# Shifted copies as four transfers a chunk, an earlier convolution and earlier LayerNorm sums in a two-layer decoder trunk

## The chip, the cores and the metric

The kernel runs on the eight cores of one Trainium2 chip. Every core computes its own part of the batch (one prompt sequence and 16 sample sequences) with the same program, and the cores exchange nothing. The time is the device time of the slowest core, in microseconds (us). On a core, PE (TensorE) multiplies matrices, ACT (ScalarE), DVE (VectorE) and POOL (GpSimd) do the elementwise work, and SP (SyncE), ACT and POOL issue DMA transfers.

## The reference

Two layers, each of two sub-layers with RMSNorm ahead. Cut to what the change touches:

```python
z = rmsnorm(x, norm1_g) @ w_in                    # D=1024 -> 5D
za, zg, zp, gate_a, gate_b = split(z)
a = za * sigmoid(zg)
a, new_conv = causal_dwconv(a, prev_conv, conv_dw)        # depthwise, 31 taps back in time
a = layernorm(a + conv_b, ln_g, ln_b)                     # over the 1024 channels of one token
a = silu(a) @ w_conv_out
p = multiscale_pool(zp, prev_pool, pos0); p = group_linear(p, w_pool) * pool_scale
x = x + (sigmoid(gate_a) * a + sigmoid(gate_b) * p) @ w_out
x = x + (gelu(g) * v) @ w_down                            # v, g: width-3 dwconv of rmsnorm(x) @ w_up
```

## The kernel before, in words

Channels lie on partitions, in 8 chunks of 128; tokens lie along the row. A core's 2192 tokens are done in two groups, one after the other, each through both layers. Group 0 has 1020 tokens in two tiles of 510 (the two-tile group). Group 1 has 1172 in tiles of 510, 510 and 152; the last holds 24 prompt tokens and the 128 sample tokens (the three-tile group). So four stages, (group, layer), follow one another, and each stage runs through: the projections of the convolution branch and pooling branch, the gate units, the merge units, the output projection, the up and the down projection. The order of the instructions on each engine is written out by hand.

**Projection chunks.** For chunks c = 2 to 7 PE does za and zg of chunk c for each tile, then `ln_sums(c - 3)`, then `conv(c - 2)`, then one chunk of zp. DVE multiplies za by the sigmoid of zg into `aext` (L1075, signal `glu`). SP then makes the shifted copies of chunk c (`shifted`, L716): the row tile `shift[c % 2]` has 128 partitions and four slices q, and slice q takes the 32 channels 32q to 32q+31, copied to four groups of 32 partitions, each copy one token further back; so one matmul (L542, K = 128, 32 output columns) takes four taps of 32 channels. That is 16 transfers of 32 rows a chunk, each row one run of 2100 bytes (two-tile group) or 3364 bytes (three-tile group). For chunks 0 and 1 SP issues slices 0 and 1 and POOL slices 2 and 3. SP waits for `conv(c - 2)` before it overwrites `shift[c % 2]`. `matrices` (L1028) builds the taps' diagonal blocks from a mask that DVE casts from an identity matrix.

**Gate units.** After chunk 7 come `conv(6)`, `ln_sums(5)` and the `mix_units`: 16 (two tiles) or 24 (three tiles) units u, each of 8 matmuls gb and 2 matmuls wp. `ln_sums(6)` stands behind unit 1, `conv(7)` behind unit 2, `ln_sums(7)` behind unit 4. PE's results go to six PSUM banks in turn; wp's bank comes free when DVE has made `pm` from it (L1261), in pairs of units, behind the odd one.

**LayerNorm.** `ln_sums` (L559, L564) adds up the mean and the mean square over the channels in banks 6 and 7. In `ln_work`, called after every unit, `STAT_HOOKS` says at which units ACT copies the mean and squares it (L865, L866) and DVE subtracts (L1225), and at which ACT takes Ln and Exp (L872, L875) and DVE forms minus mean times rstd (L1231). SP spreads the rows of rstd and of that product from 32 partitions to all 128 (L1520, 128 rows a transfer, tile `lnab`). `APPLY_HOOKS` says after which unit each of the 8 chunks of each tile is normalized: two operations on DVE (L1247, L1250), then Silu on ACT (L885). DVE works in order, so its first normalization holds up all `pm` behind it until `lnab` has landed. The merge units count on from the gate units (unit 16 or 24 is the first); each does wco, which needs all eight normalized chunks of its tile, and, two ahead, a gate projection ga.

**Weights.** POOL loads weights ahead into six slots (L1385). Its loads for chunks 4 and on wait for both shifted copies of chunks 0 and 1, its loads for the merge units for `lnab`.

## Time and profile before

| | |
|---|---|
| median of 3 runs | 2126.47 us (2126.22 to 2126.73) |
| the profiled execution | 2125.16 us |
| its span on the slowest core, core 6 | 2124.1 us |
| spans of the eight cores | 2118.5 to 2124.1 us |
| PE busy / weight load | 97% / 48% |
| DVE, ACT, POOL busy | 60%, 42%, 20% |
| mean granted TensorE clock of core 6 | 0.988 of full |

The profile is one execution on the slowest core. Busy shares are means over stages; matmuls are pipelined, so a busy PE can still run at half clock. `[4.44 <-DVE pm L1261]` behind an instruction is the engine's idle time ahead of it and what ended it. PEclk 1.00 is 2.4 GHz and 0.50 is 1.2 GHz, averaged over a stretch.

### The profile page before, as it was taken

How to read it: one execution, taken by the hardware profiler on the slowest of the kernel's cores; microseconds unless marked ns; L12 is line 12 of the kernel's file. 1: busy time of each engine (PE TensorE's matmuls, PEld its weight loads, DVE VectorE, ACT ScalarE, POOL GpSimd, SP SyncE). 2: the span in 40 equal slices, each digit the busy share in tenths (PEclk: the TensorE clock that was granted, in tenths of full speed). 3: DMA queues.
4: the chain of work that ended last, by engine and by line, in shares of the span. 5: the costliest groups of instructions: out<-in, count | busy, mean ns of one | idle time of the engine just before them, and what ended most of it. 6: DMA issues, size and time to landing. Idle time of an engine off the chain costs nothing.

```text
span 2124.1 us, 39758 instructions; the slowest of 8 cores (2118.5 to 2124.1 us)
## 1 busy us (share of the span) xinstructions
PE 2057.5 (97%) x13352; PEld 1014.7 (48%) x13352; DVE 1265.8 (60%) x2355; ACT 887.2 (42%) x1837; POOL 426.7 (20%) x596
## 2 busy tenths in 40 slices
PE   6999999999999999999998999999999999999997
PEld 2444444444444444444554555555545545555553
DVE  4647487714637487733755658884157475788813
ACT  3344255512344255442345236663133542466612
POOL 1100034402000034402000004442020000144410
PEclk9999999999999999999999999999999999999998
DMA  7745544445745534457887434434378545263345
GB/s 159 165 97 90 86 72 73 77 72 101 152 97 102 88 66 80 82 134 143 213 184 168 76 60 83 74 67 78 58 144 187 111 95 80 42 109 67 58 78 100
DMA packets 83749, 215.92 MB, mean 102 GB/s; under 512 B 16640, under 2 KB 34816, under 8 KB 83200
## 3 DMA queue, kind: packets, MB, share of 16 engines
q0 software_dynamic: 41504, 139.31, 39.0%
q1 hardware_dynamic: 37696, 65.72, 12.2%
q10 hardware_dynamic: 4352, 8.36, 1.3%
q8 instruction: 112, 1.84, 0.4%
q14 instruction: 85, 0.70, 0.1%
HBM read 284.79 MB, written 16.78 MB: 142 GB/s over the span
## 4 chain that ended last, share of the span: by engine, by line
PE 87%; DMA 4%; DVE 4%; issue 2%; ACT 1%; SPq 1%; DVEq 0%; POOL 0%; ACTq 0%; POOLq 0%
PE bank L466 33%; PE bank L646 31%; PE bank L689 14%; PE bank L542 5%; PE bank L502 2%; PE bank L455 2%; DMA wslot<-w_in 1%; DVE h L998 1%; DMA shift<-aext 1%; DMA lnab<-lns 1%; SPq L716 1%; DMA x<-tokens 1%; PE bank L559 0%; DVE pm L1261 0%; DVE wsum L1247 0%
## 5 line engine op out<-in xcount | busy, mean ns | idle before, releaser
L646 PE MATMUL bank<-h,wslot 128*128 128x512 bf16 x2816 | 615.6, 379 | 0.0
L466 PE MATMUL bank<-h,wslot 128*128 128x510 bf16 (+1 forms) x2976 | 586.9, 350 | 2.8 <-DVE pm L1261 2.0
L646 PEld LDWEIGHTS bank<-h,wslot 128*128 128x128 bf16 x2816 | 274.2, 98 | 323.5
L466 PEld LDWEIGHTS bank<-h,wslot 128*128 128x128 bf16 x2976 | 269.2, 98 | 294.9 <-issue 24.0
L1312 DVE SCALAR_TENSOR_TENSOR accg<-bank,fw,accg 128x510 f32<-128x510 f32 (+1 forms) x440 | 294.2, 669 | 101.5 <-ACT accg L948 101.3
L689 PE MATMUL bank<-act,wslot 128*128 128x510 bf16 (+1 forms) x1760 | 339.6, 348 | 0.0
L1399 POOL TENSOR_TENSOR act<-acc,gl 128x510 bf16<-128x510 f32 (+1 forms) x220 | 246.4, 1120 | 397.4 <-ACT gl L928 353.1
L1312 DVE SCALAR_TENSOR_TENSOR acc<-bank,fw,acc 128x510 f32<-128x510 f32 (+1 forms) x440 | 293.3, 667 | 11.3 <-ACT acc L948 11.0
L732 ACT ACTIVATE sq<-x 128x510 bf16<-128x510 f32 (+1 forms) x181 | 99.4, 561 | 352.0 <-DVE x L1334 252.4
L761 ACT ACTIVATE sg<-bank 128x510 f32<-128x510 f32 (+1 forms) x240 | 125.9, 531 | 281.7 <-PE bank L466 225.4
L689 PEld LDWEIGHTS bank<-act,wslot 128*128 128x128 bf16 x1760 | 160.7, 98 | 159.7
L1334 DVE TENSOR_TENSOR x<-bank,x 128x510 f32<-128x510 f32 (+1 forms) x80 | 49.0, 615 | 252.0 <-PE bank L689 252.0
L948 ACT ACTIVATE accg<-bank,fw 128x510 f32<-128x510 f32 (+1 forms) x220 | 139.7, 635 | 140.6 <-PE bank L646 140.5
L466 PE MATMUL bank<-pm,wslot 128*128 128x510 bf16 (+1 forms) x800 | 172.4, 350 | 12.3 <-DVE pm L1261 12.0
L1385 POOL DMA_DIRECT2D wslot<-w_in x80 | 42.9, 540 | 658.1 <-PE bank L466 415.8
L948 ACT ACTIVATE acc<-bank,fw 128x510 f32<-128x510 f32 (+1 forms) x220 | 137.8, 626 | 73.3 <-PE bank L646 72.5
L928 ACT ACTIVATE gl<-accg 128x510 f32<-128x510 f32 (+1 forms) x220 | 124.4, 565 | 40.3 <-DVE accg L1312 40.3
L466 PE MATMUL bank<-cs,wslot 128*128 128x510 bf16 (+1 forms) x640 | 131.4, 349 | 6.9 <-ACT cs L885 6.9
L542 PE MATMUL bank<-shift,dcv 128*32 128x510 bf16 (+2 forms) x3072 | 129.1, 319 | 3.1 <-issue 1.8
L1075 DVE TENSOR_TENSOR aext<-bank,sg 128x510 bf16<-128x510 f32 (+2 forms) x96 | 50.0, 540 | 109.1 <-ACT sg L761 108.8
L466 PEld LDWEIGHTS bank<-pm,wslot 128*128 128x128 bf16 x800 | 72.7, 98 | 86.3 <-issue 16.2
L542 PEld LDWEIGHTS bank<-shift,dcv 128*32 128x32 bf16 x3072 | 76.5, 96 | 53.1 <-issue 7.7
(113 smaller groups left out, 1557.9 us busy)
## 6 DMA issues: line engine op xcount, KB each, us to landing
wslot<-w_up POOLq DMA_DIRECT2D x88, 512.0 KB, 6.9
wslot<-w_in POOLq DMA_DIRECT2D x80, 512.0 KB, 8.8
shift<-aext SPq DMA_DIRECT2D x224, 105.1 KB, 3.6
wslot<-w_down POOLq DMA_DIRECT2D x32, 512.0 KB, 7.8
shift<-aext SPq DMA_DIRECT2D x224, 65.6 KB, 2.9
wslot<-w_conv_out POOLq DMA_DIRECT2D x16, 512.0 KB, 10.5
wslot<-w_out POOLq DMA_DIRECT2D x16, 512.0 KB, 7.4
wslot<-w_down POOLq DMA_DIRECT2D x16, 384.0 KB, 10.4
```

Source lines behind the costliest of these rows:

```text
L466: ins = nc.tensor.matmul(K.bank[b][:, 0:t.n], lhsT=w[:, kc, 128 * cc:128 * (cc + 1)], rhs=src[:, kc, t.lo:t.lo + t.n], start=(kc == 0), st ...
L542: ins = nc.tensor.matmul(cols(K.bank[b][32 * q:32 * q + 32, :], seg), lhsT=w[:, 4 * j + q, :], rhs=ext(r[:, q, :], G, 30, seg, 4 * j), sta ...
L646: return nc.tensor.matmul(K.bank[b][:, 0:2 + t.n if one else 10 * NWIN], lhsT=w[:, kc, 128 * cc:128 * (cc + 1)], rhs=rhs, start=(kc == 0), ...
L689: ins = nc.tensor.matmul(K.bank[b][:, 0:t.n], lhsT=w[:, kc % 8, 128 * (d % 2):128 * (d % 2 + 1)], rhs=K.act[:, kc, t.lo:t.lo + t.n], start ...
L732: nc.scalar.activation(out=ring[i][:, 0:n], in_=src, func=AF.Square).then_inc(S[sig].hit(key[1:] if sig == "lsq" else key), 1)
L761: nc.scalar.activation(out=K.sg[k % 3][:, 0:n], in_=K.bank[bk.get((src,) + i, 0)][:, 0:n], func=AF.Tanh if half else AF.Sigmoid, scale=0.5 ...
L928: nc.scalar.activation(out=K.gl[k % 3][:, 0:t.n], in_=K.accg[bk.get(("accg",) + i, 0)][:, 0:t.n], func=AF.Gelu_apprx_tanh).then_inc(S["gl" ...
L948: nc.scalar.activation(out=tile_cols(dst, t), in_=up_cols(b, t, 0), func=AF.Identity, scale=K.fw[l][:, fc, 2:3]).then_inc(S[sig].hit(i), 1)
L1075: ins = nc.vector.tensor_tensor(out=ext(ae, G, 30, seg, 0), in0=cols(ba, seg), in1=cols(s, seg), op=ALU.mult)
L1312: nc.vector.scalar_tensor_tensor(out=a, in0=up_cols(K.bank[bk.get((side,) + key, 0)], t, back), scalar=K.fw[l][:, fc, 2 - back:3 - back], ...
L1334: nc.vector.tensor_tensor(out=x, in0=K.bank[bk.get(("dn",) + i, 0)][:, 0:t.n], in1=x, op=ALU.add).then_inc(S["xd"].hit(i), 1)
L1399: P_.tensor_tensor(out=K.act[:, f, t.lo:t.lo + t.n], in0=K.acc[K.bk.get(("acc",) + i, 0)][:, 0:t.n], in1=K.gl[K.bk.get(("gl",) + i, 0)][:, ...
```

## The change

The shifted copies of 32 channels become one transfer: `starts` gives the source pattern with four starts one element apart for each partition, so destination partition 4p + s of slice q holds channel 32q + p at shift s. A chunk takes 4 transfers of 128 rows, and SP issues all of them; POOL issues none, and its semaphores `rinp` are gone. The mask becomes a band (partition k, column k // 4), built on POOL, and the host lays the taps out to match. In the two-tile group `conv(c)` runs one chunk earlier in the order (behind za and zg of chunk c + 1; chunk 3 does both `conv(1)` and `conv(2)`, and `conv(6)` falls into chunk 7), and its `ln_sums` with it. In both groups `conv(7)` stands behind gate unit 0 and `ln_sums(7)` behind unit 2; in the three-tile group `ln_sums(6)` stands behind unit 0. The statistics come at units 2 and 3 (two tiles) or 2 and 4 (three tiles), the normalizations at the units of the new lists. The ACT copy of the mean is gone: DVE reads the mean from PSUM and writes its product to partitions 0 on, beside rstd at 64 on, so banks 6 and 7 are held until then.

```diff
@@ -172,7 +172,7 @@
             self.lnv = one.enter_context(nc.sbuf_tensor("lnv", [128, 664], F32))
-            self.lns = one.enter_context(nc.sbuf_tensor("lns", [128, 2, 664], F32))
+            self.lns = one.enter_context(nc.sbuf_tensor("lns", [128, 664], F32))
@@ -380,9 +379,9 @@
 
-STAT_HOOKS = {2: (4, 5), 3: (4, 6)}
-APPLY_HOOKS = {2: (7, 8, 9, 10, 11, 12, 13, 14, 15, 16, 17, 18, 18, 19, 20, 21),
-               3: (8, 9, 11, 12, 13, 14, 15, 17, 18, 19, 20, 21, 23, 24, 25, 26, 27, 27, 28, 28, 29, 29, 30, 30)}
+STAT_HOOKS = {2: (2, 3), 3: (2, 4)}
+APPLY_HOOKS = {2: (6, 7, 8, 9, 10, 11, 12, 13, 14, 15, 16, 16, 17, 18, 19, 20),
+               3: (9, 10, 12, 13, 14, 15, 16, 18, 19, 20, 21, 22, 23, 24, 25, 26, 27, 27, 28, 28, 29, 29, 30, 30)}
@@ -394,6 +393,23 @@
+def close(G):
+    return G.nt == 2
+def conv_chunks(G, c):
+    if not close(G) or c == 2:
+        return (c - 2,)
+    return (1, 2) if c == 3 else (c - 1,)
+def sums_chunk(G, c):
+    return c - 3 if not close(G) or c == 3 else c - 2
@@ -534,8 +550,6 @@
                     pe.wait_ge(K.rin[c % 2], (g, l, c))
-                    if c < 2:
-                        pe.wait_ge(K.rinp[c], (g, l))
@@ -564,7 +578,7 @@
                 ins.then_inc(S["ls"].hit((g, l, c)), 1)
-                freed[6] = freed[7] = (S["lvar"], (g, l))
+                freed[6], freed[7] = (S["lna"], (g, l, 6)), (S["lna"], (g, l, 7 if G.nt > 2 else 6))
@@ -578,8 +592,11 @@
                 if c > 2:
-                    ln_sums(c - 3)
-                conv(c - 2)
+                    ln_sums(sums_chunk(G, c))
+                for c2 in conv_chunks(G, c):
+                    conv(c2)
+                if c == 3 and close(G):
+                    ln_sums(1)
@@ -587,8 +604,11 @@
 
-            conv(6)
-            ln_sums(5)
+            if not close(G):
+                conv(6)
+                ln_sums(5)
+            else:
+                ln_sums(6)
@@ -600,11 +620,11 @@
                 freed[b] = (S["pm"], i)
-                if u == 1:
-                    ln_sums(6)
+                if u == 0:
+                    conv(7)
+                    if not close(G):
+                        ln_sums(6)
                 if u == 2:
-                    conv(7)
-                if u == 4:
@@ -708,13 +728,17 @@
-def shifted(queue, landed, key, K, G, c, groups):
+def starts(rows):
+    return bass.AP(tensor=rows.tensor, offset=rows.offset, ap=[list(rows.ap[0]), [1, 4]] + [list(d) for d in rows.ap[1:]])
+def shifted(queue, landed, key, K, G, c):
     wid = 30 + G.pw + (NSEQ * 38 if G.has_s else 0)
-    for q in groups:
-        for sh in range(4):
-            queue.dma_start(out=K.shift[c % 2][32 * sh:32 * sh + 32, q, 0:wid],
-                            in_=K.aful[c % 2][32 * q:32 * q + 32, 3 - sh:3 - sh + wid]).then_inc(landed.hit(key), 16)
+    for q in range(4):
+        queue.dma_start(out=K.shift[c % 2][:, q, 0:wid],
+                        in_=starts(K.aful[c % 2][32 * q:32 * q + 32, 0:wid])).then_inc(landed.hit(key), 16)
@@ -843,7 +867,8 @@
                                                     ).then_inc(K.yold[t.idx].hit(k), 16)
-                conv_out(c - 2)
+                for c2 in conv_chunks(G, c):
+                    conv_out(c2)
@@ -862,7 +887,6 @@
                     for b, m, o, n in stat_parts(G):
-                        nc.scalar.activation(out=K.lns[64:64 + m, 1, o:o + n], in_=K.bank[b][0:m, 0:n], func=AF.Copy)
@@ -872,7 +896,7 @@
                         act.wait_ge(S["lln"], (g, l, b))
-                        nc.scalar.activation(out=K.lns[64:64 + m, 0, o:o + n], in_=K.lnv[64:64 + m, o:o + n], func=AF.Exp,
+                        nc.scalar.activation(out=K.lns[64:64 + m, o:o + n], in_=K.lnv[64:64 + m, o:o + n], func=AF.Exp,
@@ -887,10 +911,11 @@
             act.wait_ge(S["pin"], "vecs")
-            conv_out(6)
+            if not close(G):
+                conv_out(6)
             for u, (d, t) in enumerate(mix_units(G)):
                 gate("gb", "b", "sgb", "pm", (g, l, d, t.idx), t.n, half=True)
-                if u == 2:
+                if u == 0:
@@ -1032,8 +1057,6 @@
             dve.wait_ge(K.rin[c % 2], (G.idx, l, c - 2))
-            if c < 4:
-                dve.wait_ge(K.rinp[c - 2], (G.idx, l))
@@ -1042,12 +1065,8 @@
     dve.wait_ge(S["const"], "all")
-    for q in range(4):
-        ins = nc.vector.tensor_copy(out=K.mask[32 * q:32 * q + 32, :], in_=K.ident[32 * q:32 * q + 32, 32 * q:32 * q + 32])
-    ins.then_inc(S["mask"].hit("all"), 1)
     nc.vector.memset(K.hw[:], 0.0)
     nc.vector.memset(K.hx[:, :, 0:2], 0.0)
-    dve.wait_ge(S["mask"], "all")
@@ -1227,8 +1246,8 @@
                         dve.wait_ge(S["lsd"], (g, l, b))
-                        B = K.lns[64:64 + m, 1, o:o + n]
-                        nc.vector.scalar_tensor_tensor(out=B, in0=B, scalar=-1.0, in1=K.lns[64:64 + m, 0, o:o + n], op0=ALU.mult,
+                        nc.vector.scalar_tensor_tensor(out=K.lns[0:m, o:o + n], in0=K.bank[b][0:m, 0:n], scalar=-1.0,
+                                                       in1=K.lns[64:64 + m, o:o + n], op0=ALU.mult,
@@ -1363,12 +1382,16 @@
-    P_.memset(K.ident[:], 0.0).then_inc(S["const"].hit("zero"), 1)
-    pool.wait_ge(S["const"], "zero")
-    P_.affine_select(out=K.ident[:], in_=K.ident[:], pattern=[[-1, 128]], compare_op=ALU.not_equal, fill=1.0, base=0,
-                     channel_multiplier=1).then_inc(S["const"].hit("ident"), 1)
-    pool.wait_ge(S["const"], "ident")
     P_.memset(K.onesD[:], 1.0 / D)
+    P_.memset(K.band[:], 1.0).then_inc(S["mask"].hit("ones"), 1)
+    pool.wait_ge(S["mask"], "ones")
+    P_.affine_select(out=K.band[:], in_=K.band[:], pattern=[[-4, 32]], compare_op=ALU.is_ge, fill=0.0, base=0,
+                     channel_multiplier=1).then_inc(S["mask"].hit("low"), 1)
+    pool.wait_ge(S["mask"], "low")
+    P_.affine_select(out=K.band[:], in_=K.band[:], pattern=[[4, 32]], compare_op=ALU.is_ge, fill=0.0, base=3,
+                     channel_multiplier=-1).then_inc(S["mask"].hit("high"), 1)
+    pool.wait_ge(S["mask"], "high")
+    P_.tensor_copy(out=K.mask[:], in_=K.band[:])
@@ -1430,16 +1453,7 @@
             for c in (0, 1):
-                pool.wait_ge(S["fha"], (g, l, c))
-                if GROUPS[g].has_s:
-                    pool.wait_ge(S["fsa"], (g, l, c))
-                    if c == 1:
-                        pool.wait_ge(S["fsz"], (g, l, 6))
-                pool.wait_ge(S["glu"], (g, l, c, GROUPS[g].end))
-                shifted(P_, K.rinp[c], (g, l), K, GROUPS[g], c, (2, 3))
-            for c in (0, 1):
                 pool.wait_ge(K.rin[c], (g, l, c))
-                pool.wait_ge(K.rinp[c], (g, l))
@@ -1505,7 +1519,7 @@
                     sp.wait_ge(S["fsz"], (g, l, 6))
-                shifted(nc.sync, K.rin[c % 2], (g, l, c), K, G, c, (0, 1) if c < 2 else (0, 1, 2, 3))
+                shifted(nc.sync, K.rin[c % 2], (g, l, c), K, G, c)
@@ -1514,11 +1528,11 @@
                 b, o = (6, 0) if t.idx < 2 else (7, 512)
-                p = 64 + 32 * (t.idx % 2)
                 sp.wait_ge(S["lna"], (g, l, b))
                 for k in (0, 1):
+                    p = 64 * (1 - k) + 32 * (t.idx % 2)
                     nc.sync.dma_start(out=K.lnab[:, k, t.lo:t.lo + t.n],
-                                      in_=spread(K.lns[p:p + 32, k, o:o + t.n])).then_inc(S[f"lnbc{t.idx}"].hit((g, l, k)), 16)
+                                      in_=spread(K.lns[p:p + 32, o:o + t.n])).then_inc(S[f"lnbc{t.idx}"].hit((g, l, k)), 16)
@@ -1600,7 +1614,7 @@
     taps = np.concatenate([f(conv_dw)[:, ::-1], np.zeros((DEPTH, 1, D), np.float32)], axis=1)
-    taps = taps.reshape(DEPTH, CJ, 4, NCH, 4, 32).transpose(0, 2, 5, 3, 1, 4).reshape(DEPTH, 128, NCH * CJ * 4)
+    taps = taps.reshape(DEPTH, CJ, 4, NCH, 4, 32)[:, :, ::-1].transpose(0, 5, 2, 3, 1, 4).reshape(DEPTH, 128, NCH * CJ * 4)
```

## Rows read from the trace of the kernel before

**Rows 1.** The page's busy row of TensorE: busy us (share of the span), instructions.

```profile
PE 2057.5 (97%) x13352; PEld 1014.7 (48%) x13352; DVE 1265.8 (60%) x2355; ACT 887.2 (42%) x1837; POOL 426.7 (20%) x596
```

**Rows 2.** Waits of PE: who ended them, us in total, times, longest.

```profile
PE bank L466 <- DVE pm L1261: 14.0, 8, 4.5
PE bank L466 <- ACT cs L885: 6.9, 4, 2.5
```

**Rows 3.** Timeline, PE's rows behind an idle stretch: start, us, operation, [idle <-releaser].

```profile
78.71 7.04 PE L466 MATMUL bank<-h,wslot 128*128 128x510 bf16 x32 [0.68 <-DMA wslot<-w_in]
170.82 0.59 PE L466 MATMUL bank<-pm,wslot 128*128 128x510 bf16 x2 [1.36 <-DVE pm L1261]
...
206.56 1.88 PE L466 MATMUL bank<-cs,wslot 128*128 128x510 bf16 x8 [2.45 <-ACT cs L885]
...
675.93 2.48 PE L466 MATMUL bank<-cs,wslot 128*128 128x510 bf16 x8 [2.45 <-ACT cs L885]
...
1140.06 0.41 PE L466 MATMUL bank<-pm,wslot 128*128 128x152 bf16 x2 [4.44 <-DVE pm L1261]
...
1706.12 0.41 PE L466 MATMUL bank<-pm,wslot 128*128 128x152 bf16 x2 [4.52 <-DVE pm L1261]
```

**Rows 4.** Stretches behind three of these waits: length, busy times, PEclk, DMA share, GB/s.

```profile
676.00:681.00 5.00, 5.00 (x16) 1.91 (x16) 1.44 (x2) 0.27 (x1) 0.00 (x0) 0.66 0.53 99
...
1140.00:1145.00 5.00, 4.94 (x14) 1.87 (x15) 3.82 (x8) 2.10 (x6) 1.06 (x2) 0.53 0.93 256
...
1706.00:1711.50 5.50, 5.38 (x15) 2.01 (x16) 4.29 (x8) 2.57 (x6) 1.06 (x2) 0.52 0.49 147
```

**Rows 5.** Chain of waits, three tiles: end of the sums to `lnab`; start, us, what.

```profile
1125.00 0.06 PE bank L564 x2
...
1131.97 0.61 SPq L1520
1132.63 4.97 DMA lnab<-lns
```

**Rows 6.** The same chain in the two-tile group, from two gate units on.

```profile
149.98 4.41 PE bank L466 x20
154.39 0.33 PE bank L559 x4
...
161.55 5.42 DMA lnab<-lns
```

**Rows 7.** Instructions of line 1247, one of the two DVE operations that normalize.

```profile
L1247 DVE TENSOR_TENSOR wsum<-cs,lnab x52: 308/684/685, 168.6 to 1758.0; 128x510 f32<-128x510 bf16 x40, 128x152 f32<-128x152 bf16 x12
```

**Rows 8.** Issue time of one transfer on SP, ns min/median/max: 32 rows; 128 rows.

```profile
L716 SPq DMA_DIRECT2D shift<-aext x448: 507/592/2117, 48.7 to 1677.8; - x150
...
L1520 SPq DMA_DIRECT2D lnab<-lns x20: 604/1206/1603, 160.9 to 1703.4; - x20
```

**Rows 9.** Stretches with transfers inside SBUF: 128-row form, 32-row forms, a weight load.

```profile
162.00:168.00 6.00, 6.00 (x29) 2.69 (x28) 1.98 (x4) 0.99 (x2) 0.00 (x0) 1.00 0.92 170
...
1578.00:1581.00 3.00, 2.50 (x46) 1.41 (x47) 2.79 (x6) 0.43 (x3) 0.00 (x0) 1.00 1.06 253
131.00:134.00 3.00, 3.00 (x34) 1.21 (x22) 2.71 (x7) 1.92 (x4) 0.00 (x0) 1.00 0.85 160
```

**Rows 10.** Timeline of chunk 7 in the two-tile group, first layer.

```profile
128.89 0.53 POOL L1385 DMA_DIRECT2D wslot<-w_in  x1 [1.19 <-PE bank L466]
...
129.15 0.69 DVE L1075 TENSOR_TENSOR aext<-bank,sg 128x510 bf16<-128x510 f32 x1
...
132.05 3.62 PE L466 MATMUL bank<-h,wslot 128*128 128x510 bf16 x16
```

**Rows 11.** Timeline of the three-tile group: copies of chunk 7, and gate unit 0.

```profile
1100.68 11.65 SPq L716 DMA_DIRECT2D shift<-aext  x16
...
1109.09 1.90 PE L466 MATMUL bank<-h,wslot 128*128 128x510 bf16 x8
```

**Rows 12.** Timeline of the first stage: `conv(1)`, in chunk 3.

```profile
70.86 3.61 PE L542 MATMUL bank<-shift,dcv 128*32 128x510 bf16 x64
```

More of the change, by code:

```diff
@@ L185, in __init__ @@
         with ExitStack() as zero:
-            self.ident = zero.enter_context(nc.sbuf_tensor("ident", [128, 128], F32))
+            self.band = zero.enter_context(nc.sbuf_tensor("band", [128, 32], F32))
         self.zext = [sb(f"zext{i}", [128, 15 + 1044 + NSEQ * 23]) for i in range(2)]
@@ L208, in __init__ @@
         dma = lambda n: Sig(es.enter_context(nc.semaphore(n)), n, was.get(n), 16)
-        for n in [f"wload{i}" for i in range(NSLOT)] + [f"xpart{t}{k}" for t in range(2) for k in range(4)] + ["pin", "rin0", "rin1", "rinp0", "rinp1", "xin0", "xin1", "xin2", "yout0", "yout1", "yout2", "yold0", "yold1", "xnew0", "xnew1", "cin0", "cin1", "fin0", "fin1", "pout0", "pout1", "xain", "stin", "stfc", "stfp", "sfin", "lnbc0", "lnbc1", "lnbc2", "mout", "fout", "scopy"]:
+        for n in [f"wload{i}" for i in range(NSLOT)] + [f"xpart{t}{k}" for t in range(2) for k in range(4)] + ["pin", "rin0", "rin1", "xin0", "xin1", "xin2", "yout0", "yout1", "yout2", "yold0", "yold1", "xnew0", "xnew1", "cin0", "cin1", "fin0", "fin1", "pout0", "pout1", "xain", "stin", "stfc", "stfp", "sfin", "lnbc0", "lnbc1", "lnbc2", "mout", "fout", "scopy"]:
             self.s[n] = dma(n)
@@ L212, in __init__ @@
         self.rin = [self.s["rin0"], self.s["rin1"]]
-        self.rinp = [self.s["rinp0"], self.s["rinp1"]]
         self.xin = [self.s[f"xin{i}"] for i in range(3)]
```

## The prediction, made before the changed kernel ran

> **What bounds the kernel now.** I read the page's busy rows first, then PE's waits, then the timeline around each wait, the clock behind it, and the chain of waits around the LayerNorm. The reader is to see that PE is busy for 2057.5 of 2124.1 us [rows 1] and that the change neither adds nor removes a matmul, so it can win only PE's idle time and the time PE runs at half clock. Of the waits, those ended by DVE's `pm` (14.0 us in eight waits) and by ACT's `cs` (6.9 us in four) [rows 2] are the ones near the change. The timeline shows the large ones [rows 3]: 4.44 and 4.52 us at the LayerNorm of the three-tile group, 2.45 us twice where the merge units of the two-tile group go over to the second tile, 1.36 us at its LayerNorm. The stretches behind them run below 2.4 GHz: 0.53 of full over 5.0 us, 0.52 over 5.5 us, 0.66 over 5.0 us [rows 4]. PE had been idle just before each.
>
> **The change, part by part.**
>
> *The LayerNorm of the three-tile group.* PE's last sums end at 1125.06 and SP starts the first `lnab` transfer 6.9 us later; the second lands at 1137.6 [rows 5], 12.5 us behind the sums. DVE's first normalization is placed behind unit 8. It waits there, and the pair of `pm` of units 8 and 9 waits behind it, so PE stands still at the second unit of the 152 tile, unit 11, whose bank that pair frees. Two edits act. The sums are complete behind unit 2, not unit 4. And the first normalization stands behind unit 9, behind that pair. A unit of 510 columns is half of 4.41 us [rows 6], so 2.2 us, one of 152 about 0.66. From the new end of the sums, units 3 to 8 take 2.2 + 2 x 0.66 + 3 x 2.2 = 10.1 us, unit 9's gb another 1.7, ACT and DVE 0.6 and 1.3 more: the pair is done at 13.7, when `lnab` (12.5) is already there. The next `pm`, of units 10 and 11, comes behind two normalizations of 2 x 0.69 [rows 7] at 17.0; PE wants it at about 17.2. So this wait goes: 4.44 + 4.52 = 9.0 us. The half clock behind it goes as well: (1 - 0.53) x 5.0 + (1 - 0.52) x 5.5 = 5.0 us. The ACT copy that goes shortens the chain by some 0.3 us, which I leave as margin. What is late next are waits of about 1 us (unit 2, which needs the bank of unit 0 behind three convolution banks) and of about 0.5; both kinds exist now within the 14.0 us, and stay.
>
> *The LayerNorm of the two-tile group.* The sums come two units, 4.41 us [rows 6], sooner, and the first normalization one unit sooner, behind unit 6. `lnab` landed 12.3 us behind the sums (154.72 to 166.97, rows 6). From the sums it is 6.5 to the end of unit 5, 12.3 for `lnab`, 1.4 for the normalization and 0.7 for the first `pm` of the next pair: 14.4, and PE wants it at unit 9's wp, at 14.7. The 1.36 us goes and so does the one like it in the second layer; I take 1.9. In steady state DVE needs two normalizations and a pair, 2 x 1.4 + 1.3 = 4.1 us, for PE's 4.4, so it keeps up. The last normalization of the second tile moves from unit 21 to 20, one merge unit of 16 matmuls, 3.5 us, ahead, more than the 2.45 us for which PE waits. Both go: 4.9 us, and (1 - 0.66) x 5.0 = 1.7 us of clock behind the second.
>
> *Convolution one chunk behind.* No work added; `conv(c)` has less time from its copies. DVE's product of chunk 7 ends at 129.84 [rows 10], SP issues then. In the new order zp begins at 132.05 as now and is followed by `ln_sums(6)` and unit 0: `conv(7)` would begin at 132.05 + 3.6 + 0.2 + 2.2 = 138.0, 8.2 us behind the product; it now comes some 8 us later. For chunks 2 to 6 the distance is about one chunk: 48 matmuls of 0.22 us, a convolution of 3.6 [rows 12] and the sums, 14.3 us, less the 1.4 by which the product ends behind zg, and up to 0.8 where DVE has longer pooling sums in between: 12.2 at the least.
>
> *Four transfers instead of sixteen.* Issue: 16 x 0.592 = 9.5 us at the median becomes 4 x 1.206 = 4.8 [rows 8], if the new transfers, of the same 128-row form as `lnab`, cost SP the same. POOL issues 16 fewer in each stage. With this the issue is no longer what paces the copies, and the transfer itself is. That form has been seen: from 162 to 168 only `lnab` moves, at 170 GB/s with the engines 0.92 busy, while the 32-row copies reach 253 GB/s [rows 9]. So the same bytes may take more time, and that I bound from both sides. A chunk is 16 x 65.6 KB = 1.07 MB, or 16 x 105.1 KB = 1.72 MB in the three-tile group. At 170 GB/s that is 6.3 or 10.1 us, at 253 GB/s 4.3 or 6.8 us. Before the first byte pass 1.1 us and behind the last 0.4, both estimates: the first `lnab` is issued about 0.7 ahead of 161.5 [rows 6], and the stretch I took as full begins at 162. I take a value near the 170, the same form's row.
>
> The Trainium skill, "SBUF — State Buffer", section "Door 1: The DMA port swizzle", bears here: what partitions a transfer touches decides its ports, and 32 partitions reach only half of the sixteen, about 218 GB/s. The trace of `lnab`, which reads 32 partitions, is below even that. By the page a chunk would take 4.9 us, or 7.9, between my two ends.
>
> *What this does to conv(7).* Two tiles: a weight load issued at 128.89 [rows 10] is still in flight and fills the engines for about 0.85 x 3.0 = 2.6 us [rows 9]. The copies land at 129.84 + 1.1 + 6.3 + 2.6 + 0.4 = 140.2 at worst, 138.2 at best, against 138.0: a new wait of 0.2 to 2.2 us. I take 1.6, twice 3.2. Three tiles: issued at 1100.68 [rows 11], since `conv(5)` frees the tile; `conv(7)` wants it at the end of unit 0, 1109.09 + 2.2 = 1111.3. Landing 1100.68 + 1.1 + 10.1 + 0.4 = 1112.3, with a small w_pool load inside 1113.0; at the fast rate 1109.6. A wait of 0 to 1.7, I take 1.2, twice 2.4. Against `lnab` these cost nothing else, since sums and units shift together.
>
> *The other close convolutions.* 1.1 + 6.3 + 0.4 = 7.8 us in 12.2 or more, with one weight load 10.4, with two 13: hidden but for a short wait now and then. 0.5 us. In the first stage `conv(2)` moves right behind `conv(1)`, to 70.9 + 3.6 = 74.5 [rows 12]. Its copies start when `conv(0)` ends, one chunk before, at 60.2, behind those of chunks 0 and 1, and share the engines with three loads: 6.3 + 3 x 2.6 + 1.5 = 15.6 us at worst, against 14.3. 0.5 us more. The first weight wait, 0.68 us [rows 3], is then covered by the 3.5 us of `conv(2)` ahead of it and goes.
>
> *The rest.* The copies of chunk 0 in the three-tile group go first in SP's queue instead of in competition with POOL's; about 0.5 us of small waits go. The mask built on POOL is ready before the first product of 16 us, hidden; without that cover under 1 us. DVE reads PSUM instead of SBUF for one operation a stage; nothing, at worst 0.1 us each. Holding banks 6 and 7 longer is free, since the next user is the output projection.
>
> **The sum.** Gone: 9.0 + 5.0 + 1.9 + 4.9 + 1.7 + 0.7 + 0.5 = 23.7 us. New: 3.2 + 2.4 + 0.5 + 0.5 = 6.6, and 0.5 for pairs that come a little late. Net 16.6 us. From the profiled execution, 2125.16, that gives 2108.6; it lies 1.3 us below the median of the runs, 2126.47, so I predict 2109.9 for the median.
>
> **The rivals.**
> *A. The LayerNorm wait only moves in the three-tile group* (still faster). `lnab` lands with competing loads, and the margin at units 10 and 11 is 0.2 us. For it: DVE is in order and the second row of the pair has no slack. Against: the old wait needed DVE held before a pair, and the new place is behind it. Then half of 9.0 + 5.0 stays: about 2117.
> *B. The close convolutions wait for their copies* (slower). Mechanism: the 128-row form over 32 source partitions runs well below 170 GB/s, because several engines read the same few partitions at once. `conv(7)` has 8.2 us in the two-tile group, of which 1.5 are latency and 2.6 the load; in the three-tile group 10.6, of which 2.1 are not the copies; each of the ten others 12.2, of which 1.5 and on average 1.3. At 100 GB/s a chunk takes 10.7 or 17.2 us, the waits are 6.6 twice, 8.7 twice and 1.3 ten times, together 44: -23.7 + 44 = +20, 2147. It decides from about 120 GB/s (8.9 and 14.3 us: 4.8 twice, 5.8 twice, 3 for the rest). Against: 162 to 168 is this very form at 170.
> *C. The copies run near 253 GB/s* (faster still). `conv(7)` waits 0.2 us or not at all, the others never: -23.7 + 1.5 = -22.2, 2104.3. For it: `lnab` reads the upper 64 partitions alone, while the four slices of a chunk read all 128.
> The Trainium skill's "DMA: Bandwidth & Descriptors", section "Issuing engines are not separate DMA queues", says that a second issuing engine saves issue time alone. By it, moving POOL's half to SP has no price beyond SP's own 4.8 us a chunk, which is what I use.
> *D. The gain goes into the next waits* (no change): with the sums sooner, gates and normalizations meet loads of weights that now hide behind PE's waits. Against: POOL loads the merge weights when `lnab` lands, and that comes sooner too. Within 4 us, 2124.
>
> **Chances.** Forecast 0.50, C 0.15, A 0.18, D 0.08, B 0.09 (0.01 of it above 120 GB/s and faster). A difference of 0.2% (4.3 us) is about what a measurement tells from none. The forecast's own range is 2106 to 2114. The range for 8 in 10 reaches over C and A: 2101 to 2119. Faster 0.84, same 0.08, slower 0.08.
>
> **What would show it.** Right: PE's waits on `pm` in the three-tile LayerNorm below 1.2 us and the clock there at 1.00; no wait on `cs` at the second tile's first merge; SP's L716 rows in groups of four at about 1.2 us; a wait of 1 to 2 us ahead of `conv(7)` in each stage, ended by `shift<-aext`. Wrong: waits ahead of most convolutions of the two-tile group (B), a wait of over 2 us at units 11 to 14 (A), the stretch with only copies far from 170 GB/s. The prediction is wrong if PE's total idle time falls by much less than 15 us, or if half clock appears behind the new waits.

## The result, and the profile after

The changed kernel takes 2118.05 us (median of all 7 executions) against 2126.47: a ratio of 0.9953, 95% interval 0.9941 to 0.9964. Predicted were 2109.9 us, range 2101 to 2119, and a net gain of 16.6 us. The profiled executions stand at 2125.16 and 2114.17, a gain of 11.0. In some executions some cores run at a lower clock; every median below that is said to be of n runs leaves these out (here 2115.13 of 5 runs, before 2126.42 of 6), the other medians count them, and for e5 to e11, where most executions of the kernel before were of this kind, no ratio is given. The sign came as predicted, and the waits that were to go went; others came in their place. So the gain, 8.4 us by the medians, 10.0 by the ratio, 11.0 in the profiled executions, is half to two thirds of the sum.

The page of the changed kernel: its busy row, to be held beside [rows 1], and the chain that ended last.

```profile
span 2113.1 us, 39321 instructions; the slowest of 8 cores (2105.8 to 2113.1 us)
...
PE 2048.2 (97%) x13352; PEld 1014.0 (48%) x13352; DVE 1262.7 (60%) x2351; ACT 884.7 (42%) x1831; POOL 394.6 (19%) x534
...
PE 87%; DMA 6%; DVE 2%; SPq 2%; issue 1%; ACT 1%; POOL 0%; DVEq 0%; ACTq 0%; POOLq 0%
```

There are as many matmuls as before, in 9.3 us less busy time: that is clock (the mean granted clock is 0.988 on core 6 before, 0.992 on core 7 now). On the median core busy time fell by 6.6 us. DMA now has 6% of the chain, and had 4%. The waits of PE on the slowest core, which is core 7 (us in total, times, longest), beside [rows 2]:

```profile
PE bank L556 <- DMA shift<-aext: 9.0, 6, 3.5
PE bank L556 <- issue: 3.7, 3, 1.6
PE bank L482 <- DVE pm L1280: 3.2, 3, 1.1
PE bank L482 <- ACT cs L909: 2.0, 2, 1.0
PE bank L482 <- DMA wslot<-w_in: 1.5, 2, 0.8
```

`pm` fell from 14.0 to 3.2 us and `cs` from 6.9 to 2.0: 15.7 us gone, against 15.8 predicted (9.0 + 1.9 + 4.9). But line 556, the convolution, now waits 9.0 us for copies and 3.7 on "issue". The timeline says where (start, us, operation, [idle <-releaser]), beside [rows 3]:

```profile
57.00 3.62 PE L556 MATMUL bank<-shift,dcv 128*32 128x510 bf16 x64 [1.02 <-DMA shift<-aext]
...
78.37 4.94 PE L556 MATMUL bank<-shift,dcv 128*32 128x510 bf16 x64 [3.54 <-DMA shift<-aext]
...
146.79 3.62 PE L556 MATMUL bank<-shift,dcv 128*32 128x510 bf16 x64 [0.32 <-DMA shift<-aext]
...
1030.23 8.09 PE L482 MATMUL bank<-h,wslot 128*128 128x510 bf16 x48 [0.68 <-DMA wslot<-w_in]
1043.94 0.48 PE L556 MATMUL bank<-shift,dcv 128*32 128x128 bf16 x20 [1.33 <-issue]
1107.52 6.06 PE L556 MATMUL bank<-shift,dcv 128*32 128x510 bf16 x128 [2.22 <-DMA shift<-aext]
1139.15 0.59 PE L482 MATMUL bank<-pm,wslot 128*128 128x510 bf16 x2 [1.14 <-DVE pm L1280]
...
1575.16 0.42 PE L556 MATMUL bank<-shift,dcv 128*32 128x128 bf16 x13 [1.64 <-issue]
1597.09 8.09 PE L482 MATMUL bank<-h,wslot 128*128 128x510 bf16 x48 [0.82 <-DMA wslot<-w_in]
1672.84 4.38 PE L556 MATMUL bank<-shift,dcv 128*32 128x510 bf16 x128 [1.32 <-DMA shift<-aext]
```

Row 78.37 is `conv(2)` of the first stage, 146.79 `conv(7)` of a two-tile stage, 1107.52 and 1672.84 `conv(7)` of the three-tile stages. The 4.44 and 4.52 us at the LayerNorm became 1.14 and nothing. The same kernel's stretches (length, busy times, PEclk, DMA share, GB/s), beside [rows 4] and [rows 9]:

```profile
78.30:83.30 5.00, 4.93 (x68) 2.27 (x68) 1.32 (x4) 0.69 (x1) 0.00 (x0) 0.72 1.03 233
...
676.00:681.00 5.00, 5.00 (x25) 2.23 (x23) 2.81 (x4) 0.60 (x1) 0.53 (x1) 1.00 0.57 103
1107.50:1113.60 6.10, 6.08 (x132) 3.34 (x134) 0.00 (x0) 1.35 (x2) 0.00 (x0) 0.72 0.01 3
...
1139.20:1144.00 4.80, 4.80 (x24) 2.19 (x25) 4.49 (x9) 3.56 (x6) 0.23 (x1) 1.00 0.81 113
...
1700.00:1706.00 6.00, 6.00 (x30) 2.70 (x28) 5.69 (x11) 4.13 (x8) 0.35 (x1) 1.00 0.82 100
```

The clock is full where it was 0.66, 0.53 and 0.52, and lower behind two of the new waits: 0.72, between the levels of 1.2 and 2.4 GHz, right behind idle stretches of 3.54 and 2.22 us.

The slowest core does not speak for all of them. So I cut PE's instructions of each profiled execution at three places in each stage: the first convolution, the first merge matmul that reads `cs` (wco), and the first `down` matmul. The table has the median over the cores, in us: the lengths for the kernel before, and for every other kernel the difference to it (e2 and e7 without cores 2 and 3). The e-names are the experiments below. e9 is the changed kernel once more, so the difference between its column and `changed`, up to 3.5 us in the first row and 1.8 in the others, is what two executions of one kernel can differ by.

```
stretch                        before  changed   e9   e1    e2    e6    e3    e4    e5    e7   e12
projections, two tiles, 1st     125.8   +1.0  +4.5  +1.1 +17.4  +2.9  -0.1  +1.1  +4.7  +2.5  -1.7
its merge and output            238.4   -3.4  -3.4  +0.1  -3.4  -3.4  -3.4  -3.4  -3.4  -3.4  -3.4
projections, two tiles, 2nd     124.9   -0.4  -0.5  -0.6 +12.0  +3.8  -0.9  +0.3  -0.5  -0.3  -0.9
its merge and output            239.3   -4.3  -4.3   0.0  -4.3  -4.3  -4.3  -4.3  -4.3  -4.3  -4.3
projections, three tiles, 1st   156.6   -1.6  +0.2  +1.4  -2.6  +0.2  -0.4  -4.0  -4.1  -6.6  -7.6
projections, three tiles, 2nd   154.5   -2.3  -2.0  +2.7  -3.4  -3.0  -2.4  -0.5  -3.0  -3.3  -4.9
span                           2120.5  -11.0  -9.9  +5.1 +15.6  -6.8 -12.6 -11.1 -11.2 -15.9 -23.1
```

My sum by the same stretches was about +0.2, -2.5, +1.3, -4.2, -5.8, -5.7. The merges gave what was predicted and 1.0 us more; the three-tile stages gave 3.9 of 11.5 us, in e9 1.8.

### The profile page after: what moved, and what is told of

The parts are those of the page before. It is cut to its first block, busy times and chain, and to the rows that moved or that the text cites. A ratio compares the mean times of both kernels' runs of the same rounds, so it can differ in the third digit from the quotient of the medians.

```text
span 2113.1 us, 39321 instructions; the slowest of 8 cores (2105.8 to 2113.1 us)
## 1 busy us (share of the span) xinstructions
PE 2048.2 (97%) x13352; PEld 1014.0 (48%) x13352; DVE 1262.7 (60%) x2351; ACT 884.7 (42%) x1831; POOL 394.6 (19%) x534
## 4 chain that ended last, share of the span: by engine, by line
PE 87%; DMA 6%; DVE 2%; SPq 2%; issue 1%; ACT 1%; POOL 0%; DVEq 0%; ACTq 0%; POOLq 0%
PE bank L482 33%; PE bank L666 31%; PE bank L709 15%; PE bank L556 4%; DMA shift<-aext 3%; PE bank L518 2%; DMA wslot<-w_in 2%; PE bank L471 2%; SPq L740 2%; DVE h L1023 1%; DMA lnab<-lns 0%; PE bank L573 0%; DMA x<-tokens 0%; DVE x L1023 0%; ACT sg L785 0%
## 5 line engine op out<-in xcount | busy, mean ns | idle before, releaser
L482 PE MATMUL bank<-h,wslot 128*128 128x510 bf16 (+1 forms) x2976 | 580.4, 347 | 3.8 <-DVE pm L1280 2.0
```

The lines of the kernel that those rows point to most:

```text
L482: ins = nc.tensor.matmul(K.bank[b][:, 0:t.n], lhsT=w[:, kc, 128 * cc:128 * (cc + 1)], rhs=src[:, kc, t.lo:t.lo + t.n], start=(kc == 0), st ...
```

## The experiments

**The two halves apart.** e1 keeps the transfers of the change and takes back hooks and order (`close` returns False, the old unit numbers):

```diff
-STAT_HOOKS = {2: (2, 3), 3: (2, 4)}
+STAT_HOOKS = {2: (4, 5), 3: (4, 6)}
```

> The kernel of before with one part of the change: four transfers of 128 rows for each chunk, all issued by SP, with the mask and taps that fit them. Order of the convolutions and places of the LayerNorm rows are those of before. Theory (the form costs where chunks 0 and 1 of the three-tile group now stand in one queue, and gains nothing, since conv was hidden): the LayerNorm waits stay at about 4.4 us each and the cs waits at 2.45; a weight wait of 0.7 to 2.9 us appears in each three-tile stage: 2128 to 2130 us, ratio 1.001 to 1.002. Rival 1 (the form is free): 2126.5, 1.000. Rival 2 (the form brings part of the gain by itself, through earlier copies): below 2123, under 0.9985.

Measured 2129.99 us, ratio 1.0013 (1.0003 to 1.0023). Core 6 keeps both old waits and has the weight wait:

```profile
676.10 3.41 PE L482 MATMUL bank<-cs,wslot 128*128 128x510 bf16 x8 [2.45 <-ACT cs L909]
1035.07 8.09 PE L482 MATMUL bank<-h,wslot 128*128 128x510 bf16 x48 [1.83 <-DMA wslot<-w_in]
...
1140.50 0.41 PE L482 MATMUL bank<-pm,wslot 128*128 128x152 bf16 x2 [4.58 <-DVE pm L1280]
```

The form, with SP issuing all of it, gains nothing by itself and costs 1.4 and 2.7 us in the three-tile stages, as expected. e2 is the other half on the kernel of before: new order and hooks, sixteen transfers.

```diff
-                conv(c - 2)
+                for c2 in conv_chunks(G, c):
+                    conv(c2)
```

> The other part alone: new order of convolutions and sums and new places of the LayerNorm rows, but the sixteen transfers of 32 rows, with POOL's half of chunks 0 and 1, as before. Theory (order and form need each other): SP issues a chunk in about 10 us and its copies land 12 to 14 us behind the first issue, while conv(7) has 8.2 us in the two-tile group and 10.6 in the three-tile group, and the other convolutions of the two-tile group 12.2 to 14: waits of about 4 us twice, 2 to 3 us twice, and 0 to 2 us at most of the other ten, partly with half clock behind; with 20 us of LayerNorm and merge waits gone the time is 2120 to 2128, ratio 0.997 to 1.001. Rival (the copies never decide, the gain is all in the places of the rows): 2110 to 2116, ratio below 0.995.

Measured 2144.85 us, ratio 1.0082 (1.0067 to 1.0097): slower than both theories said. Core 4, timeline and the stretch behind the first wait:

```profile
85.29 5.86 PE L559 MATMUL bank<-shift,dcv 128*32 128x510 bf16 x64 [10.66 <-DMA shift<-aext]
...
158.95 1.46 PE L559 MATMUL bank<-shift,dcv 128*32 128x510 bf16 x12 [3.43 <-DMA shift<-aext]
563.73 5.31 PE L559 MATMUL bank<-shift,dcv 128*32 128x510 bf16 x64 [4.18 <-DMA shift<-aext]
...
637.09 6.43 PE L559 MATMUL bank<-shift,dcv 128*32 128x510 bf16 x64 [3.84 <-DMA shift<-aext]
...
85.30:91.30 6.00, 6.00 (x69) 2.54 (x69) 0.12 (x2) 0.73 (x2) 0.00 (x0) 0.62 0.27 67
```

`conv(7)` waits as expected; `conv(2)`, which moves a whole chunk forward, waits 8 to 10.7 us in the first stage and 2.4 to 4.2 in the second. In the three-tile stages the old form loses nothing: -2.6 and -3.4 against -1.6 and -2.3 with the new one. The parts don't add: +3 and +18 us apart, -8 together.

e6 puts only the rows and `conv(7)` elsewhere, in the kernel of before with its transfers and two chunks behind (its hooks are the new ones, too):

```diff
-                if u == 1:
+                if u == 0:
+                    conv(7)
                     ln_sums(6)
                 if u == 2:
-                    conv(7)
-                if u == 4:
                     ln_sums(7)
```

> The kernel of before with the new places of the LayerNorm rows and the sums and conv(7) two units sooner, in both groups, but with the transfers of before and the convolution two chunks behind everywhere. Theory (the places of the rows carry the whole gain; form and closeness only cost): the two-tile merge gains 3.4 and 4.3 us as now, the three-tile stages gain at least the 2.5 and 3.4 us of the run with the order alone, the two-tile stages lose only a wait of about 1 us at conv(7) each: 2111 to 2115 us, ratio 0.9925 to 0.9945. Rival (with copies that land 12 to 14 us behind their issue, conv(7) behind unit 0 waits 3 us or more in every stage, with half clock behind it): 2118 to 2124, ratio above 0.996.

Measured 2117.1 us (median of 9 runs; before on that chip 2123.1, of 6 runs). Core 4:

```profile
143.64 5.25 PE L542 MATMUL bank<-shift,dcv 128*32 128x510 bf16 x64 [2.70 <-DMA shift<-aext]
614.27 5.31 PE L542 MATMUL bank<-shift,dcv 128*32 128x510 bf16 x64 [3.10 <-DMA shift<-aext]
```

So the rival held in its time and nearly in its waits (2.5 to 3.6 us in the two-tile group, 2.0 to 3.5 with three tiles): `conv(7)` behind unit 0 needs faster copies, in the two-tile group above all. That is what the form is for. But the theory was not all wrong either: with neither the form nor the close convolution, this kernel has 6.0 us of the gain.

**Is it worth being one chunk behind?** e3:

```diff
-    return G.nt == 2
+    return False
```

> The changed kernel with the convolution two chunks behind in the two-tile group too, as in the three-tile group (conv(6) before the units, conv(7) behind unit 0). Theory (being one chunk behind brings nothing and costs its waits): conv(2) of the first stage no longer waits (3.5 us and half clock of 1.3 us on the slow cores), the conv waits of 0.3 to 1.5 us in the two-tile group go, the LayerNorm is as before in place: 3 to 6 us below the changed kernel, 2112 to 2115, ratio 0.993 to 0.9945. Rival (it is what lets the sums stand at unit 2: without it the evictions of conv(6) and conv(7) pile up on ScalarE and the sums wait 1 to 2 us a stage): no better than the changed kernel, 2117 to 2121, ratio 0.9955 to 0.9975.

Measured 2114.51 us, ratio 0.9942 (0.9929 to 0.9954). Both two-tile stages are shorter than in the changed kernel, by 1.1 and 0.5 us, and no convolution there waits over 0.5 us once `conv(0)` has begun. The intervals overlap (0.9941 to 0.9964), so of the time I say only: closeness brings nothing, and its waits go with it. Against e6, which lacks closeness too, e3 has the new form, and gains 12.6 us on the median core where e6 gains 6.8. Against e6, e2 has closeness with the old form, and its two-tile stages are 14.5 and 8.2 us longer. So of the three parts the new places of the rows gain by themselves, the form adds to them, and closeness costs much without the form and brings nothing with it. The first stage has a weight wait of 0.8 to 2.2 us instead.

**What makes the weights late in the three-tile stages?** The changed kernel's SP queue in the last stage:

```profile
1556.18 6.42 SPq L740 DMA_DIRECT2D shift<-aext  x4
1562.70 2.14 SPq L1527 DMA_DIRECT2D npp<-tailP  x1
1564.88 1.84 SPq L1528 DMA_DIRECT2D nps<-tailP  x1
1566.99 6.37 SPq L740 DMA_DIRECT2D shift<-aext  x4
```

Four issues take 6.4 us, not 4.8, and two stores stand behind them: chunk 1's copies begin 10.8 us behind chunk 0's, though its product is done at 1557.7. POOL waits for their landing with its next loads. e4 moves the stores:

```diff
-                if G.last:
-
-                    p = 7 - c
+                for p in ((() if c == 0 else (7, 6) if c == 1 else (7 - c,)) if G.last else ()):
```

> The changed kernel, with the two stores of pooling tails of chunk 0 in the last group issued by SP behind the copies of chunk 1 instead of between. Theory (SP's queue is what makes chunk 1 late there, so POOL's weight loads, which wait for it, and with them PE): copies of chunk 1 begin about 4 us earlier, the weight waits of 0.7 to 2.9 us in the three-tile stages go: 1.5 to 3 us below the changed kernel, ratio 0.994 to 0.9948. Rival (the transfer's rate is what makes chunk 1 late, the queue only hands it on, or the loads are late for another reason): same weight waits, same time within 0.5 us.

Measured 2115.42 us, ratio 0.9947 (0.9932 to 0.9962). No core has a weight wait above 0.4 us in the first three-tile stage, where six of the changed kernel have one and all eight of e9, and in the second two cores have one instead of seven. That shows the cause. The time doesn't: the intervals overlap, the first stage falls by 2.4 us more and the second gives 1.8 back, both little more than `changed` and e9 differ by. In the second `conv(7)` waits 1.5 to 3.9 us, where it waits 1.3 to 2.3 in the changed kernel and 1.4 to 3.0 in e9; core 6:

```profile
1668.25 6.06 PE L556 MATMUL bank<-shift,dcv 128*32 128x510 bf16 x128 [3.48 <-DMA shift<-aext]
```

e5 gives POOL its half back, in the new form:

```diff
+                shifted(P_, K.rinp[c], (g, l), K, GROUPS[g], c, (2, 3))
```

> The changed kernel, in its own form of transfer, but POOL again issues half of the transfers of chunks 0 and 1 (two of 128 rows each). Theory (SP's queue alone is what makes chunk 1 late in the three-tile group): chunk 1 lands some 3 to 4 us sooner, the weight waits of 0.7 to 2.9 us in the three-tile stages go, the rest stays: 2115 to 2117 us, ratio 0.9945 to 0.995. It shows too whether two queues that read different partitions at one time move more than 170 GB/s: then chunk 0 of the two-tile group lands under 6.5 us behind its issue instead of 7.6 to 8.4. Rival (the 128-row form's rate is the limit, whoever issues): chunk 0 lands as late as now and the weight waits stay.

Measured 2116.2 us (median of 6 runs; before 2123.1), as expected. The weight waits go (one of 0.5 us is left in the 16 three-tile stages, two on each core), and these stages gain 4.1 and 3.0 us. Chunks 0 and 1 have landed there 24 to 26 and 19 to 21 us behind the first issue, 27 to 29 and 21 to 22 in the changed kernel. The cause stands: SP's queue. The rate hardly moves: in the two-tile group both chunks have landed 11.6 to 13.4 us behind the first issue, 11.9 to 14.2 in the changed kernel. The first stage's `conv(2)` waits 1.8 to 6.5 us, up to 5.6 in e9.

**The first normalization's unit.** e8 puts it back behind unit 8, the sums left where they are:

```diff
-               3: (9, 10, 12, ...
+               3: (8, 10, 12, ...
```

> The changed kernel with the first normalization of the three-tile group behind unit 8 again, as before the change; the sums stay two units sooner. Theory of the prediction (DVE is in order; what it waits for at unit 8 holds back the pair of units 8 and 9): lnab lands 12.5 us behind the sums, unit 8 ends 10.8 to 12 us behind them, so DVE waits 1 to 2 us and the pair comes that much late: a pm wait of 1 to 3 us at unit 11 in each three-tile stage, where the changed kernel has 0 to 1.2. Rival (the sums alone did it, the unit of the first normalization doesn't matter): no pm wait above 1.2 us.

One run, 2120.51 us. In the first three-tile stage all eight cores get the wait back, 3.1 to 4.6 us, more than the 1 to 3 expected:

```profile
1140.34 0.29 PE L482 MATMUL bank<-pm,wslot 128*128 128x152 bf16 x2 [4.34 <-DVE pm L1280]
```

In the second stage it is 0.7 at most. So the unit decides in one stage; in the other the sooner sums were enough.

**`conv(7)` of three tiles one unit later**, its sums too (e7):

```diff
-                if u == 0:
+                if u == (0 if close(G) else 1):
                     conv(7)
```

> The changed kernel with conv(7) and the last sums of the three-tile group one unit later (behind units 1 and 3 instead of 0 and 2). Theory (the copies of chunk 7 are what PE waits for there, and the LayerNorm has room since its sums now end no later than they do behind that wait): the waits of 1.3 to 2.7 us at conv(7) and the half clock behind them go, the one at pm stays at 1 us or below: 3 to 5 us below the changed kernel, 2113 to 2115. Rival (the LayerNorm chain of 12.5 us has no room: the pm wait takes what the conv wait gave, up to 2.2 us a stage more): within 1 us of the changed kernel.

Measured 2107.9 us (median of 6 runs; before on that chip 2123.1). That is 15.2 below before, where the changed kernel is 8 to 11 below: 4 to 7 us gained, 3 to 5 expected. In 11 of the 16 three-tile stages `conv(7)` waits no more, and no `pm` wait stands at the LayerNorm at all, though its sums are a unit later; only the wait of 1.0 us at the bank of unit 0 is one of 1.3. I gave that chain too little room.

**Together.** e9 is the changed kernel again, e10 has e3, e4, e5 and e7 (the later `conv(7)` for three tiles alone), e11 lets POOL's loads of the first stage wait for chunk 0 only, e12 repeats e11.

```diff
-                if u == 0:
+                if u == (0 if G.nt == 2 else 1):
                     conv(7)
...
-            for c in (0, 1):
+            for c in (0, 1)[:1 if (g, l) == (0, 0) else 2]:
                 pool.wait_ge(K.rin[c], (g, l, c))
```

> The changed kernel unedited, on the same chip as the two that follow, to compare them with. All theories: 2114 to 2121 us, ratio 0.994 to 0.9965; the waits where they were: conv(2) of the first stage 0.5 to 4 us by core, conv(7) of the three-tile group 1.3 to 2.7, a weight wait of 0.7 to 3 in the same stages.

> The changed kernel with four edits together: the convolution two chunks behind in both groups, POOL again issuing half of chunks 0 and 1, the stores of chunk 0 behind the copies of chunk 1, and conv(7) and the last sums of the three-tile group one unit later. Theory (each wait has its own cause, and the gains add): first stage about 2 us less than the changed kernel, three-tile stages 5 and 1 us less by conv(7) and about 1 to 2 us more by the weight waits: 2105 to 2109 us, ratio 0.990 to 0.992. Rival (the room is shared: what one wait gives the next takes, as the later stores gave 2.5 us in one stage and lost 1.8 in the other): 2111 to 2114, no better than the best single edit.

> The same, and in the first stage POOL begins its weight loads when the copies of chunk 0 have landed, not those of chunk 1. Theory (the weight wait of 1.0 to 2.2 us at chunk 3 of that stage comes from loads that begin late): that wait goes, 1 to 1.5 us below the combined kernel. Rival (the loads share the engines with chunk 1's copies, which then land late): conv(1) waits for as much, same time within 0.5 us.

> The combined kernel with the earlier loads, unedited, to get an interval beside the kernel before. Theory (the gains of the single edits add): 2101 to 2105 us, ratio 0.988 to 0.9905, and by stages as before: no wait in the two-tile group's projections, 5 to 7 us less than the kernel of before in the first three-tile stage, 3 to 5 in the second. Rival (the low time of its last profile was a lucky execution): 2106 to 2112.

On one chip, medians of three runs each: e9 2116.2, e10 2102.0, e11 2102.8 us. So e10 is 3 us faster than its theory said, and e11's own edit changes nothing that shows. e12 measured 2102.41, ratio 0.9896 (0.9879 to 0.9914): it beats both kernels. Its page and waits of PE:

```profile
PE 2046.3 (97%) x13352; PEld 1014.0 (48%) x13352; DVE 1263.2 (60%) x2351; ACT 883.8 (42%) x1831; POOL 403.6 (19%) x550
...
PE bank L559 <- issue: 4.3, 4, 2.7
PE bank L483 <- DVE pm L1285: 2.6, 2, 1.3
...
PE bank L559 <- DMA shift<-aext: 1.4, 1, 1.4
```

The copies cost 1.4 us on the slowest core, where they cost 9.0.

## Why the prediction came out as it did

*Right.* Of the `pm` waits 10.8 us went, for 9.0 + 1.9, and of the `cs` waits 4.9, for 4.9; e8 shows that for one three-tile stage the reason given, DVE held ahead of a pair, is the right one. The clock behind the two-tile merge came back, and behind the LayerNorm. The rate of the copies was bounded well. With next to nothing but copies on the engines:

```profile
98.00:102.50 4.50, 4.50 (x23) 2.03 (x21) 2.63 (x8) 2.75 (x5) 0.00 (x0) 1.00 0.91 210
...
1646.00:1654.00 8.00, 8.00 (x44) 3.89 (x43) 2.15 (x7) 2.41 (x7) 0.00 (x0) 1.00 0.94 195
```

210 and 195 GB/s lie between the 170 that I took and 253; chunks alone on core 7 landed 7.1 to 7.6 and 11.5 to 11.8 us behind their issue, where I had 7.8 and 11.6. The Trainium skill, "SBUF — State Buffer", section "Door 1: The DMA port swizzle", gives about 218 GB/s for 32 partitions; the trace agrees better with it than with the row I took. `conv(7)` of two tiles waited 0 to 1.5 us; my 1.6 was the upper end.

*Wrong: "about 0.5 us of small waits go" for chunks 0 and 1.* Instead a weight wait of 0.7 to 2.9 us appeared in most three-tile stages. I counted SP's issue as 4 x 1.206 us, from `lnab`, whose transfers are smaller than a three-tile copy; there it is 6.4 (a single one takes 0.54 to 3.57 us, 0.71 at the median). And I did not list what SP has between the two chunks, the stores, nor who waits for chunk 1's landing, POOL. e4 and e5 show both. The prediction's step that moving POOL's half to SP has no price beyond the issue left out the place in the queue.

*Wrong size: `conv(2)` of the first stage,* put at 0.5 us, 15.6 at worst for 14.3. Its copies took 17.4 us (60.83 to 78.24), the wait is 3.54 on core 7 and 0.5 to 3.8 on the others, with a granted clock of 0.72 behind it on core 7. I had put copies and three loads one behind the other, 6.3 + 7.8. In that stretch 1.9 MB of weights and 1.1 MB of copies moved, and the packets alternate: between 69 and 75 us each 1.5 us held 56 to 68 weight packets and 40 to 63 of copies. The Trainium skill, "DMA: Bandwidth & Descriptors", section "Queues, rings and completion order", says that an engine takes turns between its queues; by it the copies end with the loads, not ahead of them, and the trace agrees: the three loads issued next to them, from 61.81 on, landed at 70.9, 74.3 and 78.1. No run kept those loads away from the copies, so this cause is read from the records and not shown by an experiment.

*Wrong size: `conv(7)` of three tiles,* put at 1.2 us: 1.3 to 2.7, in e9 up to 4.4, and in 6 of the 16 cases (9 in e9) a lower clock behind it, some 1.7 us each, for which the sum had nothing. Chunk 7's copies were issued from 1094.52 on and had landed at 1107.5, 13.0 us; I had 12.3. The cure was cheap, one unit later (e7), because my estimate of the LayerNorm's margin, 0.2 us, was too small.

*Half clock behind new waits* was on my list of what would make the prediction wrong, and so was "PE's total idle time falls by much less than 15 us". Both happened: the waits of PE that the profile lists sum to 51.6 us before and 48.5 after. The time fell all the same, since PE's busy time shrank, by 9.3 us between the slowest cores and by 6.6 on the median core, where I had 6.7 of clock. What failed is the idle time: I had 9.9 us of it, and the listed waits fell by 3.1 between the slowest cores and by 4.1 on the median core. Of my rivals D, the gain going into weight loads, was the nearest to the truth in the three-tile stages, at 8%. The profiled executions differ by 11.0 us, on the slowest core as on the median one, and the medians of all executions by 8.4, because the profiled one is the fastest of the changed kernel's seven. That 2118.05 lies inside the range of 2101 to 2119 is partly luck: the upper end was there for rival A, and A did not happen (the `pm` waits left at the LayerNorm are 1.2 us at most, 1.7 in e9).

## What to carry to other kernels

An issue moved to another queue takes its place behind everything there and in front of everybody who waits for its landing: list both, with the issue time of the same size of transfer. Where several things are changed together, price each with the others absent: here the new places of the rows were worth 6 us alone, the form nothing alone and some 6 on top of them, and the convolution one chunk behind cost over 20 us without the form and brought nothing with it. A consumer placed as close as the producer allows should be tried one unit later before the copies are made faster.

## What the runs showed of the hardware

**PE seems to wait for its own instructions.** "issue" waits stand at fixed matmuls: in `conv(0)` of the last stage, after 115 of its 128 matmuls, 1.1 to 1.9 us on all eight cores of the changed kernel, but on four in e9, the same kernel. Before, two cores stood there for 0.5 and 0.7 us. In the records of the DMA engines 24 of the changed kernel's 25 issue waits above 0.4 us end 1.2 to 1.6 us behind the end of a 16,384-byte packet of the instruction queue. On core 7, PE stopped at 1573.5, the packet ran from 1572.75 to 1573.66, PE went on at 1575.16. The Trainium skill, "Runtime: NRT & Kernel Launch", section "Instruction fetch mechanics", has blocks of 16 KiB, mostly hidden. In the trace most are hidden: of 896 such packets on the eight cores 24 have a wait behind them, all with the engines over 0.9 busy in the 3 us before, and 246 others with engines over 0.8 busy have none. The waits come to 4.1 us on the mean core of the changed kernel, 2.9 in e9 and 2.3 before. That the packet is their cause is read from the timing alone. What brings it late is open: with POOL's half back e5 has one such wait in `conv(0)`, of 0.5 us, but e12, which has that half too, has 0.7 to 2.9 us on seven cores.

**Half clock doesn't follow from a wait's length alone.** Behind 2.22 us the 128 matmuls of `conv(7)` took 6.06 us, above; on core 4 of e8 behind 2.79 us they took 4.39, at a granted clock of 1.00 (0.72 above):

```profile
1111.35 4.39 PE L556 MATMUL bank<-shift,dcv 128*32 128x510 bf16 x128 [2.79 <-DMA shift<-aext]
```

What else decides stays open.
